# Splitting a third moving operand ahead of time in a Strassen-style down projection

**Trace summary.** How to read it: one execution, slowest core, us unless ns; L and a number is a source line. 1 busy time by engine, 2 the same in 40 slices (tenths; PEclk the granted TensorE clock), 3 DMA queues, 4 the chain that set the end, 5 groups by cost and what they waited for, 6 DMA issues and landing times. The chain is left out here.

```text
span 2203.1 us, 39382 instructions
## 1 busy us (share of the span) xinstructions
PE 2122.2 (96%) x15452; PEld 2008.7 (91%) x15452; DVE 1595.8 (72%) x2279; ACT 774.5 (35%) x1348; POOL 525.0 (24%) x503
## 2 busy tenths in 40 slices
PE   6899999999999999999999999998999999999998
PEld 5899999999998888877898887988999999999987
DVE  7977777779789578899535155369778778696884
ACT  6422332233333324547412034154233223333332
POOL 1011211201000156778635321520111112010002
PEclk9999999999999999999999999999999999999998
DMA  3133232336623221153401062312232332456322
GB/s 141 59 109 112 104 138 93 123 142 249 251 97 147 80 88 39 60 150 105 170 29 59 20 248 81 133 40 78 90 128 109 118 118 98 173 218 251 123 103 82
DMA packets 77304, 261.91 MB, mean 119 GB/s; under 512 B 8711, under 2 KB 20999, under 8 KB 63623
## 3 DMA queue, kind: packets, MB, share of 16 engines
q1 hardware_dynamic: 74240, 256.98, 31.8%
q10 hardware_dynamic: 2951, 3.35, 0.5%
HBM read 186.21 MB, written 71.31 MB: 117 GB/s over the span
## 5 line engine op out<-in xcount | busy, mean ns | idle before, releaser
L920 PE MATMUL ps<-act_hi,op_hi 128*128 128x272 f32 x1712 | 495.8, 290 | 18.8 <-DVE sg L2180 8.4
L921 PE MATMUL ps<-act_lo,op_hi 128*128 128x272 f32 x1712 | 496.5, 290 | 0.0
L922 PE MATMUL ps<-act_hi,op_lo 128*128 128x272 f32 x1712 | 495.6, 290 | 0.0
L920 PE MATMUL ps<-t_hi,op_hi 128*128 128x272 f32 x1392 | 403.4, 290 | 5.6 <-DVE op_lo L2156 5.6
L922 PE MATMUL ps<-t_hi,op_lo 128*128 128x272 f32 x1392 | 402.9, 289 | 0.0
L921 PE MATMUL ps<-t_lo,op_hi 128*128 128x272 f32 x1392 | 402.7, 289 | 0.0
L920 PEld LDWEIGHTS ps<-act_hi,op_hi 128*128 128x128 f32 x1712 | 325.1, 190 | 22.3 <-issue 17.9
L1605 ACT ACTIVATE op_hi<-sums 128x512 fp32r<-128x512 f32 (+2 forms) x232 | 139.3, 601 | 563.1 <-DVE sums L2162 314.7
L921 PEld LDWEIGHTS ps<-act_lo,op_hi 128*128 128x128 f32 x1712 | 324.8, 190 | 0.0
L922 PEld LDWEIGHTS ps<-act_hi,op_lo 128*128 128x128 f32 x1712 | 324.5, 190 | 0.0
L818 POOL TENSOR_TENSOR hid_o<-hid_o 128x544 f32<-128x544 f32 x72 | 114.0, 1583 | 779.9 <-DMA hid<-hid_o 775.7
(11 more groups left out here) (353 smaller groups left out, 3951.3 us busy)
## 6 DMA issues: line engine op xcount, KB each, us to landing
raw_gu<-in_w_gu SPq DMA_DIRECT2D x40, 1024.0 KB, 6.0
w_raw<-in_w_plain SPq DMA_DIRECT2D x54, 512.0 KB, 3.3
hid<-hid_o SPq DMA_DIRECT2D x20, 1088.0 KB, 4.9
hid_t<-hid_o SPq DMA_DIRECT2D x18, 1088.0 KB, 4.0
hid_h<-sum_hi SPq DMA_DIRECT2D x16, 544.0 KB, 5.3
x<-x_keep SPq DMA_DIRECT2D x16, 544.0 KB, 6.2
raw_dq<-in_w_dq SPq DMA_DIRECT2D x8, 1024.0 KB, 6.0
ck_T<-in_ck SPq DMA_DIRECT2D x8, 1024.0 KB, 6.6
```

What stands on the lines that cost most here:

```text
L920: pe.matmul(out, wh, ah, start=(first and n == 0), stop=False, skip_group_check=goes_on)
L921: pe.matmul(out, wh, al, start=False, stop=False, skip_group_check=goes_on)
L922: ins = pe.matmul(out, wl, ah, start=False, stop=end, skip_group_check=goes_on)
```

**Old kernel.**

| | before |
|---|---|
| median of 3 runs | 2206.6 us (2204.94 to 2206.67) |
| the profiled execution's own time | 2204.94 us |
| its span in the trace | 2203.1 us |
| PE (TensorE matmul) busy | 2122.2 us, 96% |
| DVE (VectorE) busy | 1595.8 us, 72% |
| ACT (ScalarE) busy | 774.5 us, 35% |
| POOL (GpSimd) busy | 525.0 us, 24% |
| mean granted TensorE clock | 0.990 |

**Task.**

```python
def swiglu(x, w_gate, w_up, w_down):
    return (jax.nn.silu(x @ w_gate) * (x @ w_up)) @ w_down

x = x + 0.5 * swiglu(rmsnorm(x, p['g_ffn1']), p['w1_gate'], p['w1_up'], p['w1_down'])
...    # mixer, output projection, cross attention
x = x + 0.5 * swiglu(rmsnorm(x, p['g_ffn2']), p['w2_gate'], p['w2_up'], p['w2_down'])
```

**Change tried.**

- `hid_h` holds three half rows per hidden pair instead of two. ScalarE makes one high part more, VectorE one low part more, and SyncE issues one store more.
- Step 5 joins `SPLIT_OPS`: in a quad that opens a group its operand is loaded as high and low and is no longer split there.
- In such a quad the weight sums and high parts of the next quad follow the order of the other quads, and are no longer put off.
- The last moving sum at the head of a feed-forward layer moves from GpSimd to VectorE.
- On the SyncE queue the second residual reload goes ahead of the load for step 6, and the weight load of quad `QUADS + 3` goes from before the last pair's stores to behind them and four reloads.

```diff
-SPLIT_OPS = (3, 4)
-RAW_OPS = (0, 1, 2, 5, 6)
+SPLIT_OPS = (3, 4, 5)
+RAW_OPS = (0, 1, 2, 6)
-OUTS = 2
+OUTS = 3
...
+        sum_off = (X0 + 2 * ROW, X0 + KH * ROW + 3 * ROW + 4 * TH)
+        sum_hi = [at(f"sum_hi{i}", [P, 1, w], sum_off[i], F32R) for i, w in enumerate((T, TH))]
...
+        end_off = (X0 + KH * ROW + 2 * ROW + 4 * TH, X0 + KH * ROW + 2 * ROW)
+        end_hi = [at(f"end_hi{i}", [P, 1, w], end_off[i], F32R) for i, w in enumerate((T, TH))]
...
             def store_highs(f, i, high=sum_hi):
-                sp.dma_start(t_in["hid_h"][:, i, :, :].rearrange("p a n -> p (a n)"), high[:, 0, :].bitcast(F32))\
+                sp.dma_start(t_in["hid_h"][:, i, 0:2, :].rearrange("p a n -> p (a n)"), high[0][:, 0, :].bitcast(F32))\
                   .then_inc(f["t_out"], 16)
+                sp.dma_start(t_in["hid_h"][:, i, 2, :], high[1][:, 0, :].bitcast(F32)).then_inc(f["t_out"], 16)
...
                 x_again(1, 0)
                 load_down(f, dq, QUADS + 1)
-                load_moving(f, 0)
+                load_moving(f, 0, range(6))
+                sp.wait_ge(f["quad_mm"], upto(f, "quad_mm", STEPS * QUADS))
                 sp.wait_ge(*x_back_again(f, 1, 1))
                 x_again(1, 1)
+                load_moving(f, 0, range(6, 7))
                 store_hidden(f, PAIR_AT.index(FI - 1), upto(f, "hid_f", 2 * NC + 4 * (FI - 1)))
                 for m in range(2):
                     x_again(2, m)
                 load_down(f, dq, QUADS + 2)
-                load_down(f, dq, QUADS + 3)
-                store_sums(f, PAIR_AT.index(FI - 1), upto(f, "sum_lo", SUMMED))
+                store_sums(f, PAIR_AT.index(FI - 1), upto(f, "sum_lo", 2 * SUMMED))
                 store_highs(f, PAIR_AT.index(FI - 1), end_hi)
                 sp.wait_ge(f["t_out"], upto(f, "t_out", 16 * OUTS * SUMMED))
                 for q in (3, 0):
                     for m in range(2):
                         x_again(q, m)
                 for n in range(QUADS + 3, ALL_QUADS):
-                    if n > QUADS + 3:
-                        load_down(f, dq, n)
+                    load_down(f, dq, n)
...
-            def last_moving_sum(f):
-
-                pool.wait_ge(f["t_sum"], upto(f, "t_sum", 6))
-                pool.wait_ge(f["t_lo"], upto(f, "t_lo", 4))
-                for a in range(0, KH, 2):
-                    pool.tensor_tensor(x[:, a:a + 2, 0:TH], x[:, KH + a:KH + a + 2, 0:TH],
-                                       x[:, KH + a:KH + a + 2, TH:T], ALU.subtract).then_inc(f["t_sum"], 1)
...
-                act.activation(high[:, :, :], hid_o[:, 0:1, :], ACT.Copy).then_inc(f["sum_hi"], 1)
+                act.activation(high[0][:, :, :], hid_o[:, 0:1, :], ACT.Copy).then_inc(f["sum_hi"], 1)
+                act.activation(high[1][:, :, :], hid_o[:, 1:2, 0:TH], ACT.Copy).then_inc(f["sum_hi"], 1)
...
-                    if u.opens_group() and j in (1, 2):
-                        refill_hi(f, u.group(), 4 + j)
+                    if u.opens_group() and j == 3:
+                        refill_hi(f, u.group(), 6)
...
-                    if u.opens_group() and j == 2:
-                        for v in range(3):
-                            quad_hi(f, n, 1 - s, v)
-                    elif prepare and not (u.opens_group() and j < 2) and not (n.opens_down() and j == STEPS - 1):
+                    if prepare and not (n.opens_down() and j == STEPS - 1):
                         quad_hi(f, n, 1 - s, j)
...
+                for i, part in enumerate((hid_o[:, 0:1, :], hid_o[:, 1:2, 0:TH])):
+                    made = 2 * (SUMMED - 1) + i + 1 if u.down() else 0
+                    dve.wait_ge(f["sum_hi"], upto(f, "sum_hi", made) if made else u.turn(2, upto(f, "sum_hi", i - 1)))
+                    dve.tensor_tensor(part.bitcast(F32R), part, high[i][:, :, :].bitcast(F32), ALU.subtract)\
+                       .then_inc(f["sum_lo"], 1)
...
+                def last_low():
+                    quad_lo(f, u, s, 6)
+                    if prepare:
+                        quad_sums(f, n, 1 - s)
+
                 if not u.opens_down():
-                    quad_lo(f, u, s, 6)
-                if not u.opens_group() and prepare:
-                    quad_sums(f, n, 1 - s)
+                    last_low()
...
                 if u.opens_down():
-                    quad_lo(f, u, s, 6)
-                if u.opens_group():
-                    refill_lo(f, g, 5)
+                    last_low()
...
                 if u.opens_group():
                     refill_lo(f, g, 6)
-                    quad_sums(f, n, 1 - s)
                     for j in range(3):
                         low(j)
...
+                dve.wait_ge(f["t_sum"], upto(f, "t_sum", 6))
+                dve.wait_ge(f["t_lo"], upto(f, "t_lo", 4))
+                moving_sum(f, 0, 0, KH, 0, KH, TH)
                 dve.wait_ge(f["t_sum"], upto(f, "t_sum", 8))
```

More of the change, by code:

```diff
@@ L252, in build @@
         hid_o = at("hid_o", [P, 2, T], X0)
-        sum_hi = at("sum_hi", [P, 1, T], X0 + 2 * ROW, F32R)
-        end_hi = at("end_hi", [P, 1, T], X0 + KH * ROW + 2 * ROW + 4 * TH, F32R)
+        sum_off = (X0 + 2 * ROW, X0 + KH * ROW + 3 * ROW + 4 * TH)
+        sum_hi = [at(f"sum_hi{i}", [P, 1, w], sum_off[i], F32R) for i, w in enumerate((T, TH))]
+        assert X0 + KH * ROW + 2 * ROW + 4 * TH + ROW <= sum_off[1] and sum_off[1] + 4 * TH <= A0
+        end_off = (X0 + KH * ROW + 2 * ROW + 4 * TH, X0 + KH * ROW + 2 * ROW)
+        end_hi = [at(f"end_hi{i}", [P, 1, w], end_off[i], F32R) for i, w in enumerate((T, TH))]
         def half(row, h):
@@ L449, in build @@
                        quad_ev=EVICTS * ALL_QUADS, p1_kept=ALL_QUADS, scaled=3 * QUADS // 2, up_own=3 * QUADS // 2,
-                       sum_hi=SUMMED, sum_lo=SUMMED, t_made=4 * SUMMED, t_out=16 * OUTS * SUMMED, x_added=3 * DOWN_QUADS,
+                       sum_hi=2 * SUMMED, sum_lo=2 * SUMMED, t_made=4 * SUMMED, t_out=16 * OUTS * SUMMED, x_added=3 * DOWN_QUADS,
                        mv_hi=len(RAW_OPS) * len(DOWN_GROUPS), mv_lo=len(RAW_OPS) * len(DOWN_GROUPS),
@@ L622, in load_ffn @@
                     load_quad(f, w, i * 2 + 4, 0)
-                    store_sums(f, i, i + upto(f, "sum_lo", 0))
+                    store_sums(f, i, i * 2 + upto(f, "sum_lo", 0))
                     store_highs(f, i)
@@ L838, in _ @@
             split_first(f)
-            last_moving_sum(f)
             hidden_sums(f)
```

**Forecast.** The prediction took TensorE, busy 96% of the span, to bound the kernel. A late-load cost of 20 us less a gain of 11 us made +9 us, so 2216 us, from 2203 to 2225.

**Effect.** The edit cost 1.3% of the run time.

The changed kernel took 2236.24 us (median; 2232.41 to 2237.94), against 2206.64 us before: a ratio of 1.0132, 95% interval 1.0114 to 1.0149. It is 29.6 us slower, beyond the upper end of the forecast, 2225 us. The profiled execution took 2234.07 us, with a span of 2232.2 us; busy PE is 2128.1 us, 5.9 more than before, so 23.2 of the 29.1 us more in the span are TensorE standing still.

The account below looks back on a forecast made before the run.

Parts of the forecast that it names:

- the gain: Down projection: per layer 1.9 us idle and 1.5 us clock back at first opening, 2 us from later groups; 11 us in all.
- The step on the late load: Fourth down quad: weight load lands at 2000.3 us, TensorE's step 4 stalls 8.4 us plus 1.5 us lowered clock; 20 us in all.
- The lost clock: Opening of the first down group: granted clock 0.70 in the following 5 us; 1.5 us per layer counted back.
- The step on the head of the layer: Head of a feed-forward layer: first moving sum goes from GpSimd to VectorE, counted as nothing.

**Why the forecast missed: the cost was nearly right, the gain never came.**

**The main cause.** The kernel became 29.6 us slower (2206.64 to 2236.24) chiefly because the weight load of the fourth down quad went behind the last pair's stores, the wait for their landing and four residual reloads. With that one move made in the old kernel, and nothing else, it took 2226.87 us, 20.2 us more; with it undone in the changed kernel, 2214.87 us, 21.4 us less. The chain is VectorE's program order: the weight sums that read the load stand ahead of the eviction of u (the step in which VectorE takes one of the quad's results out of its bank `ps`), and TensorE's step 4 (the fifth of a quad's seven products) needs u. VectorE stood 17.46 us at the sums in the first layer and 14.79 us in the second. TensorE's longest waits for u were 10.7 us in one layer and 8.0 in the other, with the granted clock at 0.50 in the window after.

**The step on the late load held.** The forecast had the load land 10.6 us after its issue, and from that 8.4 us of stall and 1.5 us of lowered clock per layer, 20 us in all. Measured on the stretch from the second down quad to the fourth: 12.6 and 9.5 us, 22.1 in all in the changed kernel, and 18.6 for the move alone. The stall of TensorE was 10.7 and 8.0 us, and the rest of the growth, 1.9 and 1.5 us, is near the 1.5 us booked for the clock. In the second layer two errors nearly cancelled, which was luck: counted from the second down quad's u, the load was issued 1.4 us later than forecast and landed in 8.7 us instead of 10.6.

**The step that failed is the gain.** The forecast counted 11 us back: 3.4 us in each layer at the opening of the first down group, and 2 us in each from the later groups. In place of the gain of 6.8 us the opening cost 2.3 and 2.2 us more than before, and the stretch with the later groups took 0.9 us more in the first layer and 0.4 us less in the second. Three things had been left out.

- At the first opening the loads set the pace in the changed kernel, not VectorE's sums. The forecast rested on the 3.06 us of 5 in which TensorE was busy, and on the weight sums that VectorE made late. Those did go out of the way: TensorE no longer waited 1.9 us for them. But step 6 (the quad's last product) needs an operand that lands behind the new tensor, a residual reload and its wait. TensorE then waited 4.4 and 4.3 us for that operand's low part, against 0.8 and 0.7 us before. The timeline of SyncE after (second layer) shows the queue, with issues that take 2 to 3 us instead of 0.4:

```profile
1949.93 1.95 SPq L579 DMA_DIRECT2D t_lo<-hid_t  x1
1951.91 2.79 SPq L581 DMA_DIRECT2D t_hi<-hid_h  x1
1954.80 2.56 SPq L638 DMA_DIRECT2D x<-x_keep  x1
1957.47 0.50 SPq L579 DMA_DIRECT2D act_raw<-hid  x1
```

  Before the change, that last load was issued at 1936.66 us, 6.6 us ahead of the quad's first u (1943.23); after, 4.0 us ahead of it (1961.51). ScalarE waited for it until 1970.65 us, and VectorE 3.28 us behind ScalarE:

```profile
1970.65 2.02 ACT L1629 ACTIVATE act_hi<-act_raw 128x2176 fp32r<-128x2176 f32 x1 [3.65 <-DMA act_raw<-hid]
```

```profile
1972.70 2.43 DVE L2278 TENSOR_TENSOR act_lo<-act_raw,act_hi 128x2176 fp32r<-128x2176 f32 x1 [3.28 <-ACT act_hi L1629]
```

  The clock was lowered here too: in the changed kernel the granted clock is 0.58 behind the halt, and 0.74 in the window after that, where the old kernel had 0.96 and 0.70:

```profile
1968.30:1973.30 5.00, 2.67 (x22) 2.45 (x20) 1.72 (x3) 2.54 (x2) 0.02 (x1) 1.00 1.02 425
1973.30:1978.30 5.00, 3.03 (x13) 3.06 (x14) 5.00 (x3) 0.00 (x0) 4.84 (x3) 0.58 0.54 226
```

  With all loads and stores in the old order the changed kernel took 2209.36 us, still 1.0014 times the old one (1.0004 to 1.0024): the split and the earlier sums paid nothing even then. TensorE still waited 2.6 and 2.9 us for step 6's low part there. The extra tensor, the third store and the earlier sums were never timed one by one, so how the missing gain divides among them stays open.

- The lost clock was booked as if only the old, short halt caused it. A new halt at the same place costs it again, as these windows show.

- Earlier weight sums are also earlier readers of the weights. In the openers of the later groups they now stand ahead of u, which delays it by two operations of 0.42 to 0.43 us in the last group:

```profile
2121.76 0.42 DVE L2148 TENSOR_TENSOR dq_lo<-sums,dq_hi 128x256 fp32r<-128x256 f32 x1
2122.21 0.43 DVE L2139 TENSOR_TENSOR sums<-raw_dq 128x256 f32<-128x256 f32 x1
2122.67 0.42 DVE L2141 TENSOR_TENSOR sums<-sums,raw_dq 128x256 f32<-128x256 f32 x1
2123.01 0.72 DVE L2321 SCALAR_TENSOR_TENSOR u<-ps,p 128x544 f32<-128x544 f32 x1
```

  In the old kernel u followed `dq_lo` at once there (2092.49 and 2092.82 us). And at the next quad a raw_dq load behind the last loads of the layer held the sums up for 2.95 us in the second layer, against 1.79 before; TensorE waited 2.0 us for u there, against 0.6. The load did not come later: the sums began 15.6 us after the opener's `dq_lo`, against 15.5 before, but VectorE was ready for them at 12.7 us instead of 13.7. What the opener had gained was lost to a load that came no earlier. With the old queue order TensorE's wait for u at that quad was still there, 2.6 us in the first layer and 3.0 in the second. The opener of the group of three pairs did gain. From the u ahead of it to the u behind it (the fourth quad to the sixth) it took 38.2 and 37.6 us, against 38.9 before; the quad behind it took 0.6 us more.

**The step on the head of the layer held.** The forecast counted the moving sum's move from GpSimd to VectorE as nothing. In the old kernel two VectorE operations ran long while GpSimd made that sum:

```profile
1507.97 5.47 POOL L825 TENSOR_TENSOR x<-x 128x1088 f32<-128x1088 f32 x2 [62.71 <-DVE t_lo L2138]
...
1508.44 2.62 DVE L2106 TENSOR_TENSOR hid_t<-hid_t,rstd 128x512 f32<-128x512 f32 x1
...
1511.46 2.30 DVE L2106 TENSOR_TENSOR hid_t<-hid_t,rstd 128x288 f32<-128x288 f32 x1
```

After, they take 0.69 and 0.46 us, 3.8 us less, and the sum's 2.48 us and VectorE's wait of 1.25 us for ScalarE take the same 3.7 us back. The span up to the first down quad is 1.5 us shorter, and the second layer, from its norm to its first down quad, 0.3 us. Neither is clear of noise: up to that quad the old kernel with only the late load, whose code is the old one until then, was 0.5 us shorter, and the changed kernel 3.2 us with the late load put back early and 0.9 us with the whole queue order put back. The Trainium skill's page "SBUF — State Buffer" (section Terms) says that VectorE and GpSimd share one port pair, which one of them holds for a whole instruction, and that the loser stands for the whole instruction; the two long operations agree, and so does the one of 1.83 us (0.68 alone) beside GpSimd's sums in the down projection.

**What was not in the sum.** From the last down quad of the first layer to the first of the second the changed kernel took 3.9 us more: 4.2 us more up to the second layer's norm, where the code is unchanged, and 0.3 less behind it. In its attention stage the granted clock is lowered, where the old kernel kept it in the same stage; first the old kernel's windows, then the changed one's:

```profile
1055.00:1060.00 5.00, 3.31 (x20) 2.25 (x18) 4.97 (x5) 3.08 (x6) 4.92 (x4) 1.00 0.09 26
1060.00:1065.00 5.00, 4.36 (x38) 4.33 (x39) 0.58 (x1) 1.02 (x1) 4.76 (x7) 1.00 0.32 104
```

```profile
1070.00:1075.00 5.00, 3.62 (x22) 2.26 (x18) 4.97 (x5) 3.36 (x6) 4.92 (x4) 1.00 0.09 26
1075.00:1080.00 5.00, 4.04 (x21) 4.02 (x21) 0.91 (x1) 1.02 (x1) 4.76 (x6) 0.64 0.30 97
1080.00:1085.00 5.00, 5.00 (x24) 4.09 (x26) 0.00 (x0) 0.00 (x0) 4.76 (x8) 0.50 0.03 11
```

From the first `cat_lo` operation of that stage to the next norm the changed kernel took 3.3 us more than the old one, and the old kernel with only the late load, which had such a fall as well, 1.8 us more. The two variants of the changed kernel that issue that load early had none, and took the old kernel's time there to within 0.1 us. So it fell in both traces with the late load and in none of the three others; with one trace of each kernel that may be chance, and why it fell stays open.

**The sum again**, in the forecast's terms: its +9 us; 16 us where it booked a gain of 11 and the openings and later groups lost 5.0; 2.1 us more for the late load; 3.9 us between the layers; 1.5 us less at the head and 0.5 less at the end. That makes 29.1 us but for rounding, the difference of the two spans.

**What to carry to other kernels.**

When an operand is loaded ready-made to spare engines a conversion, look at the DMA share of that very stretch first: where it is already near 1 (1.03 here), the extra bytes may only move the wait to whatever is loaded behind them. In a queue that issues in program order, place each load by its first reader, and ask what stands behind that reader in its engine's own order: here one load moved past a wait for stores and four reloads cost 20 us, because an eviction stood behind its first use. A gain read from an idle stretch counts only up to the next thing that ends late there.

**What the runs showed of the hardware.**

- A halt of TensorE was paid for twice. After 5 us without a matmul (2015 to 2020 us) the granted clock was 0.50 in the next 5 us and 0.97 in the 5 after that.
- In the changed kernel three issues of SyncE in a row, from 1949.93 us, took 1.95 to 2.79 us each, with the DMA engines' share at 1.04 to 1.05. The share alone does not tell it: issues at 1940.90 and 1946.91 us took 0.37 us each with the share at 1.00 to 1.04, and the one at 1957.47 us took 0.50 with 1.04. The slow ones came after some 12 us of a share near 1.
- The same code, with nearly the same busy shares of TensorE ahead of it (3.31 and 3.62 us of 5), kept a granted clock of 1.00 in one trace and fell to 0.50 in another.
